# Two-layer hybrid decoder on eight cores: the order of the first tile's loads, sines and query projection

**Trace summary.** How to read it: one execution, slowest core, us unless ns; L and a number is a source line. 1 busy time by engine, 2 the same in 40 slices (tenths; PEclk the granted TensorE clock), 3 DMA queues, 4 the chain that set the end, 5 groups by cost and what they waited for, 6 DMA issues and landing times.

```text
span 1868.5 us, 37176 instructions; the slowest of 8 cores (1863.0 to 1868.5 us)
## 1 busy us (share of the span) xinstructions
PE 1818.7 (97%) x11693; PEld 1047.1 (56%) x11728; DVE 1389.8 (74%) x2624; ACT 890.2 (48%) x1523; POOL 177.5 (9%) x167
## 2 busy tenths in 40 slices
PE   5999999999999999999998999999999999999999
PEld 3665555555555555555554755555575555555555
DVE  5877777775795959595977877877769686869694
ACT  3554353443362626262643644535435363636362
POOL 4211001012200000000113110110121000000000
PEclk9999999999999999999999999999999999999999
DMA  9963322408994030302964434232199821121102
GB/s 192 177 134 70 88 52 77 99 18 176 185 188 136 2 115 1 110 7 72 181 140 88 84 90 97 35 90 92 50 185 192 175 60 55 55 55 55 55 19 60
DMA packets 134285, 178.05 MB, mean 95 GB/s; under 512 B 36944, under 2 KB 103760, under 8 KB 134096
## 3 DMA queue, kind: packets, MB, share of 16 engines
q0 software_dynamic: 32000, 63.68, 21.6%
q1 hardware_dynamic: 100800, 111.30, 21.4%
q10 hardware_dynamic: 1296, 0.69, 0.2%
HBM read 197.88 MB, written 34.64 MB: 124 GB/s over the span
## 4 chain that ended last, share of the span: by engine, by line
PE 93%; DMA 3%; DVE 2%; issue 2%; ACT 1%; SPq 0%; DVEq 0%; POOL 0%; ACTq 0%; POOLq 0%
PE ps L679 34%; PE ps L630 17%; PE ps L692 17%; PE ps L664 6%; PE ps L648 6%; PE ps L486 3%; PE ps L499 3%; PE ps L513 2%; PE ps L616 2%; DMA Wq<-wq 1%; PE ps L536 1%; DMA qk<-qkn 1%; PE ps L550 1%; DVE th L1837 1%; DMA xA<-xw 0%
## 5 line engine op out<-in xcount | busy, mean ns | idle before, releaser
L679 PE MATMUL ps<-hF,Wup 128*128 128x438 bf16 (+3 forms) x3520 | 638.2, 342 | 0.0
L1869 DVE SCALAR_TENSOR_TENSOR acc<-ps,vecs_s,acc 128x436 f32<-128x436 f32 (+3 forms) x880 | 527.9, 654 | 31.3 <-ACT acc L1309 28.7
L1309 ACT ACTIVATE acc<-ps,vecs_s 128x436 f32<-128x436 f32 (+3 forms) x440 | 308.3, 702 | 428.4 <-PE ps L679 427.2
L679 PEld LDWEIGHTS ps<-hF,Wup 128*128 128x128 bf16 x3520 | 341.4, 97 | 293.5
L630 PE MATMUL ps<-hM,Wgp 128*128 128x384 bf16 (+3 forms) x2304 | 389.0, 313 | 1.0 <-ACT th L1299 1.0
L692 PE MATMUL ps<-gT,Wdn 128*128 128x436 bf16 (+3 forms) x1760 | 318.5, 341 | 0.0
L630 PEld LDWEIGHTS ps<-hM,Wgp 128*128 128x128 bf16 x2304 | 222.0, 98 | 121.7 <-issue 4.8
L692 PEld LDWEIGHTS ps<-gT,Wdn 128*128 128x128 bf16 x1760 | 170.0, 97 | 144.1 <-issue 0.5
L1837 DVE SCALAR_TENSOR_TENSOR th<-th,ps 128x384 f32<-128x384 f32 (+3 forms) x288 | 149.0, 519 | 102.3 <-PE ps L648 94.7
L1299 ACT ACTIVATE th<-ps 128x384 f32<-128x384 f32 (+3 forms) x288 | 131.0, 463 | 146.6 <-PE ps L630 101.8
L1887 DVE TENSOR_TENSOR xf<-ps,xf 128x436 f32<-128x436 f32 (+3 forms) x80 | 47.6, 597 | 155.2 <-PE ps L692 145.0
(11 more groups left out here) (152 smaller groups left out, 1498.1 us busy)
## 6 DMA issues: line engine op xcount, KB each, us to landing
Wup<-wup POOLq DMA_DIRECT2D x44, 512.0 KB, 30.2
Wgp<-wgp POOLq DMA_DIRECT2D x16, 1024.0 KB, 28.4
x<-xr SPq DMA_DIRECT2D x72, 192.0 KB, 2.1
Wdn<-wdn POOLq DMA_DIRECT2D x16, 704.0 KB, 64.4
xr<-xw SPq DMA_DIRECT2D x40, 192.0 KB, 5.0
xf<-x SPq DMA_DIRECT2D x32, 218.0 KB, 2.8
x<-xf SPq DMA_DIRECT2D x32, 218.0 KB, 2.1
xf<-x SPq DMA_DIRECT2D x32, 205.0 KB, 3.8
```

The lines of the kernel that those rows point to most:

```text
L679: i = t.matmul(ps[:, b, 0:w], lhsT=m.Wup[j][:, gv, kc, :], rhs=m.hF[:, kc, 0:w], start=(kc == 0), stop=(kc == 7))
L1309: a.activation(out=m.acc[:, v % 3, gv, 0:w], in_=ps[:, (2 * v + gv) % 5, 2:2 + w], func=AF.Identity, scale=m.vecs[:, l, 62 + ch * 3 + 2:62 ...
L1869: v.scalar_tensor_tensor(out=acc, in0=ps[:, (2 * q + gv) % 5, k:k + w], scalar=m.vecs[:, l, 62 + ch * 3 + k:62 + ch * 3 + k + 1], in1=acc, ...
```

**Old kernel.**

| | us |
|---|---|
| median of 3 runs | 1869.32 |
| lowest, highest | 1868.43, 1893.95 |
| the profiled execution's own time | 1869.52 |
| its span on the slowest core (core 0) | 1868.5 |
| spans of the other cores | 1863.0 to 1867.5 |
| TensorE busy | 1818.7 (97%) |
| VectorE busy | 1389.8 (74%) |
| ScalarE busy | 890.2 (48%) |
| GpSimd busy | 177.5 (9%) |

**Computes.**

```python
for l in range(DEPTH):                                   # DEPTH 2, x: (2, 8192, 1024) f32
    h = rms_norm(x, norm1[l])
    z = h @ w_in[l]
    x_pool, q, k, v, u_s, v_s, gates = jnp.split(z, splits, axis=-1)   # 256|512|128|128|256|256|3072

    y_a = pool_mixer(x_pool, w_pool[l], pool_scale[l]) @ w_proj_a[l]

    q = apply_rope(rms_norm(q.reshape(B, S, N_Q_HEADS, HEAD_DIM), q_norm[l]), cos, sin)
    k = apply_rope(rms_norm(k.reshape(B, S, N_KV_HEADS, HEAD_DIM), k_norm[l]), cos, sin)
    v = v.reshape(B, S, N_KV_HEADS, HEAD_DIM)
    y_b = swa_attention(q, k, v, sinks[l]) @ w_proj_b[l]         # window 128, blocks of 128

    y_c = spatial_gating(u_s, v_s, w_s[l], b_s[l], sgu_v_norm[l]) @ w_proj_c[l]

    g = jax.nn.sigmoid(gates.astype(jnp.float32)).astype(x.dtype).reshape(B, S, N_BRANCHES, D_MODEL)
    merged = g[:, :, 0] * y_a + g[:, :, 1] * y_b + g[:, :, 2] * y_c
    x = x + merged @ w_out[l]

    h = rms_norm(x, norm2[l])
    up = causal_dwconv(h @ w_up[l], conv_w[l], conv_b[l])        # D_FF 2816, width 3
    gate, val = jnp.split(up, 2, axis=-1)
    x = x + (jax.nn.silu(gate) * val) @ w_down[l]
```

**Change tried.** Three things in the opening of the first layer. SyncE waits for the queries' weights before it issues the second tile's x, and issues the small constants of the second layer and of the gating bias behind it; ScalarE's queue keeps only the rotary inputs, the first layer's vectors and its rows. ScalarE takes all eight squares and the root of the first norm first, then the first layer's exponential of the sinks, then the two sines; the second layer's exponential of the sinks stands behind the second norm's squares. TensorE projects the queries of block 2 ahead of the pool inputs of the blocks 0 and 1.

```diff
--- before.py
+++ after.py
@@ -250,6 +250,7 @@
         self.d_cp = sem("d_consts_pool")
         self.d_ct = sem("d_rope_inputs")
         self.d_cv = sem("d_vectors")
+        self.d_cr = sem("d_rows_first_layer")
         self.d_cs = sem("d_consts_act")
         self.d_ab = sem("d_pool_matrices")
         self.d_pb = sem("d_pool_matrices_first_tile")
@@ -714,9 +715,9 @@
         kv(0, 2)
         warm(0, 8)
         tr(0, 0)
+        q(0, 2)
         pool_in(0, 0, 0)
         pool_in(0, 0, 1)
-        q(0, 2)
         pool_in(0, 0, 2)
         tr(0, 1)
         warm(0, 16)
@@ -1318,24 +1319,17 @@
     a.dma_start(out=m.posi[:], in_=m.posw_d).then_inc(m.d_ct, 16)
     a.dma_start(out=m.invf[:], in_=m.invf_d).then_inc(m.d_ct, 16)
     a.dma_start(out=m.vecs[:, 0], in_=m.vecs_d[0]).then_inc(m.d_cv, 16)
-    a.dma_start(out=m.rows[:, 0], in_=m.rows_d[0]).then_inc(m.d_cs, 16)
-    a.dma_start(out=m.rows[:, 1], in_=m.rows_d[1]).then_inc(m.d_cs, 16)
-    a.dma_start(out=m.vecs[:, 1], in_=m.vecs_d[1]).then_inc(m.d_cs, 16)
-    a.dma_start(out=m.hv, in_=m.hv_d).then_inc(m.d_cs, 16)
-    for l in range(2):
-        a.dma_start(out=m.brep[:, l], in_=m.brep_d[l]).then_inc(m.d_cs, 16)
+    a.dma_start(out=m.rows[:, 0], in_=m.rows_d[0]).then_inc(m.d_cr, 16)
     a.wait_ge(m.v_ini, 1)
-    squares(n_mix(0, 0), 0, 6)
+    squares(n_mix(0, 0), 0, 8)
+    rsqrt(n_mix(0, 0), 2)
+    a.wait_ge(m.d_cr, 16)
+    a.activation(out=m.esink[:, 0, :], in_=m.esink[:, 0, :], func=AF.Exp).then_inc(m.a_ini, 1)
     a.wait_ge(m.v_ini, 12)
     a.activation(out=m.sinT[:], in_=m.trig[:, 2, :].rearrange("p (a b) -> p a b", a=NBLK), func=AF.Sin).then_inc(m.a_ini, 1)
     a.wait_ge(m.v_ini, 13)
     a.activation(out=m.cosT[:], in_=m.trig[:, 3, :].rearrange("p (a b) -> p a b", a=NBLK), func=AF.Sin).then_inc(m.a_ini, 1)
-    squares(n_mix(0, 0), 6, 8)
-    rsqrt(n_mix(0, 0), 2)
-    a.wait_ge(m.d_cs, 16 * 6)
-    for k in range(2):
-        a.activation(out=m.esink[:, k, :], in_=m.esink[:, k, :], func=AF.Exp).then_inc(m.a_ini, 1)
-    a.wait_ge(m.a_ini, 4)
+    a.wait_ge(m.a_ini, 3)
 
     def first_tile():
         v_copy(0, 0)
@@ -1363,6 +1357,8 @@
         exp(0, 2, 0)
         squares(n_mix(0, 1), 7, 8)
         exp(0, 2, 1)
+        a.wait_ge(m.d_cs, 16 * 5)
+        a.activation(out=m.esink[:, 1, :], in_=m.esink[:, 1, :], func=AF.Exp).then_inc(m.a_ini, 1)
         log(n_mix(0, 1), 1)
         at(0, 1)
         root(n_mix(0, 1))
@@ -1895,7 +1891,7 @@
 
     norm0(0)
     v.memset(m.Vaug[:], 1.0).then_inc(m.v_lay, 1)
-    v.wait_ge(m.a_ini, 4)
+    v.wait_ge(m.a_ini, 3)
 
     def first_tile():
         weigh(0, 0)
@@ -1934,6 +1930,8 @@
         vgate_normed(0, 0)
         mask(0, 3, 0)
         mask(0, 3, 1)
+        v.wait_ge(m.a_ini, 4)
+        v.wait_ge(m.d_cs, 16 * 5)
         sgu_bias(0, 0)
         sgu(0, 0)
         pv(0, 3)
@@ -2495,8 +2493,14 @@
         if l == 0:
             load_x0(0)
             y.wait_ge(m.a_mn, 8)
+            y.wait_ge(m.d_q, 16)
             for half in range(2):
                 load_xn(n_mix(0, 1), x0, tile_start(0, 1), half)
+            y.dma_start(out=m.rows[:, 1], in_=m.rows_d[1]).then_inc(m.d_cs, 16)
+            y.dma_start(out=m.vecs[:, 1], in_=m.vecs_d[1]).then_inc(m.d_cs, 16)
+            y.dma_start(out=m.hv, in_=m.hv_d).then_inc(m.d_cs, 16)
+            for k in range(2):
+                y.dma_start(out=m.brep[:, k], in_=m.brep_d[k]).then_inc(m.d_cs, 16)
             y.wait_ge(m.v_h, 8 * (n_mix(l, 1) + 1))
             load_xr(l, 0)
         for tau in range(NMT):
```

**Effect.** About level: a run takes 0.4% more time than it did.

| | before | after |
|---|---|---|
| median of 20 runs, us | 1869.22 | 1878.91 |
| lowest, us | 1867.82 | 1874.91 |
| the profiled execution's own time, us | 1869.52 | 1877.54 |
| span of its slowest core, us | 1868.5 (core 0) | 1876.5 (core 6) |
| granted TensorE clock, mean of the cores | 0.997 to 0.998 | 0.994 to 0.997 |

The ratio of after to before is 1.004, with a 95% interval of 1.0023 to 1.0057: the kernel became slower by about 7.5 us (0.004 of 1869). The undisturbed medians are 1869.0 us (15 executions) and 1877.2 us (12), a difference of 8.2 us.

A forecast was written before the change was run, and what follows sets the result against it. It took opening TensorE to be short of weights, with DMA engines full from 9 us. 6.0 us gained, less 1.3 for a table load and 0.4 for late x, gave 4.3 less: 1865.0 us, 8 in 10 between 1860.5 and 1869.3.

The forecast's parts named there:

- the 0.45 MB of constants: Opening DMA: about 0.45 MB of constants share the full engines with the queries' weights and the second tile's x.
- The landing of x: Second tile's x, asked for near 26 us: at half the bandwidth its second part lands near 42, ScalarE wants it near 39.
- the 0.4 us taken: Cost of late x: ScalarE wants it near 39 us but has about 3 us idle just behind, so 0.4 us.
- The opening: First tile's start: earlier first projection, no wait for Wq and a filled wait for ScalarE, together 6.0 us gained.
- 3.2 us up to the first projection: First projection, which started at 24.38 us behind Wkv, starts near 21.2: 3.2 us gained.
- 1.5 for Wq: TensorE's 1.52 us wait for Wq in the opening goes.
- 1.3 for the gap behind it: The third block's queries, put ahead of the pool projections, fill TensorE's 1.29 us wait for ScalarE.
- The 1.4 MB taken out of the way: Opening DMA: roughly 1.4 MB less ahead, some 6 us at 180 to 220 GB/s; Wq lands near 26 us, Wkv near 21.
- the sines' 1.4 us: First norm: the sines (0.71 us each), moved behind the root, release the norm 1.4 us sooner.
- The added table load: First exponentials: sines between functions of another table bring a 1.28 us load, for which TensorE's second scores wait; 1.3 given back.
- The other side that the forecast named: Second tile: x lands near 48 us, ScalarE's queue stands still, the second norm slips with it, for 1871 us.

**Why the forecast of 4.3 us less was wrong.**

**The main cause.** The change made the kernel 7.5 us slower by the ratio of 1.004, 8.2 us by the medians of the undisturbed executions (1869.0 and 1877.2), because five small constants, 0.45 MB, were put into the same queue behind the second tile's x, while ScalarE waits for all five, from 59 us on (core 6), ahead of the logarithm of the second norm. The last of them landed between 58.9 and 65.6 us on the eight cores. The wait stopped ScalarE for 2.5 to 6.5 us on the eight cores, and TensorE behind it for 3.3 to 7.3, where it had waited 1.0. With only that wait and the exponential behind it moved to a later place, all loads left as changed, the kernel took 0.9994 of the time before (interval 0.9968 to 1.002), 0.7 us more by the undisturbed medians: nearly the whole loss was gone. That kernel also lets VectorE wait for the exponential later; but TensorE's long wait names ScalarE's copy `attnT`, right behind the logarithm, as its end.

**The step that failed** is one that the forecast did not have. It named the 0.45 MB of constants only as bytes taken out of the way. It didn't ask when they would land now, nor who waits for them, although the diff writes a wait for all five in front of the logarithm. The numbers to see it were in the trace: x had taken 21.4 us to land, and the weights behind Wq keep the engines full past 80 us, so x issued near 26 us, as forecast, could be expected near 48. At x's own rate (1.57 MB in 21.4 us) the 0.45 MB behind it are 6 us more, an estimate of 54 us; the logarithm, at 57.9 us in the kernel before (core 0), was to come some 4 us sooner. No margin was left. The exponential that the wait guards is used in the second layer, hundreds of microseconds away.

**The landing of x was mis-sized.** The forecast had x asked for near 26 us and its second part in at 42, at half the bandwidth. It was asked for at 28.6 and landed near 52: 1.57 MB (1536 KB) in 23.2 us are 68 GB/s, where the core moved 197 GB/s from 28.6 to 51.8 us. The row from the kernel before already had the right number, 21.4 us under the same competition. The Trainium skill says in "DMA: Bandwidth & Descriptors", section on queues, rings and completion order, that an engine goes round-robin between the queues that have work, a packet at a time. This case's trace agrees that neither queue starves the other, but the share of x was about a third of the bytes and not half.

**What late x did.** On core 6 ScalarE stood 6.1 and 6.9 us for it, and not the 0.4 us taken. It passed 3.4 us on to TensorE. After that wait and the next, of 1.7 us for the exponentials behind their table load, the queries of block 3 ran at the lower clock, 8 products in 3.48 us instead of 1.89. As means of the eight cores, TensorE in the changed kernel was 5.2 us ahead of the kernel before at the transposes of block 1 and 0.5 us behind it at the first product with Wu (55.1 against 54.6). So late x, with the table load, used up the lead; it is a small part of the loss. In the kernel before, x made late by itself gave a ratio of 0.9997 (0.9969 to 1.0025), which can't tell 0 from 4 us; but all nine undisturbed executions (1873.35 to 1875.99 us) lay above all 23 of the kernel before on that chip (1869.89 to 1873.20), 2.4 us apart in the median. There TensorE was 2.7 us ahead at the transposes and 4.3 behind at the first product with Wu, though part of this can be the difference of the chips.

**The opening was nearly right in size, and partly by luck.** The forecast had 6.0 us by earlier Wkv and Wq, an earlier norm, and the queries of block 2 moved up; it was 5.2 us (42.1 to 36.9). Its three terms were 3.2 us up to the first projection, 1.5 for Wq and 1.3 for the gap behind it; as means of the eight cores they were 1.9, 1.8 and 1.5. The first was too large: the wait for Wkv, read off core 0, was that core's alone, and on the seven others the first projection waited for `hM`, before and after. The 1.4 MB taken out of the way are also 6.4 to 7.8 us at the 180 to 220 GB/s that the forecast names, and not 6; the queries' weights landed 5.2 us sooner after their issue (17.6 us against 22.8), on core 6 against core 0, and 3.6 sooner on core 6 alone (21.2 before). And the norm came sooner by 1.6 us (`hM` from 20.2 to 18.6) for another reason than the sines' 1.4 us. On core 6 ScalarE had its squares done by 14.5 us, but TensorE's two last sums stood behind a fixed run of 24 products of ones until 16.35, and they had started at 16.45 before. What came out of the path was the table load of 1.28 us ahead of the logarithm: with no sine between them, squares and logarithm use the same table. That 1.28 us is so near to the forecast's 1.4 is chance.

**The added table load was right.** The sines between the exponentials brought a load of 1.28 us ahead of the first exponentials; TensorE's wait there grew on core 6 from 0.48 to 1.68 us, by 1.2. The Trainium skill's page "ScalarE: Activation LUTs", under what a table load costs, gives about 1283 ns for the load and about 1380 ns more for a drain. The load agrees with the trace, 1.28 us; a drain does not show here: the copy ahead of the load ends at 42.58, the load runs from 42.60 to 43.88, and the exponential starts at 43.90.

**The clock was left out.** Where TensorE stood for 3.4 and 4.4 us, its granted clock fell from 1.00 to 0.50, from 2.4 to 1.2 GHz; the mean was 0.81 in 35 to 45 us and 0.77 in 60 to 75. The first fall cost the 1.6 us by which the eight products above were longer. The second cost about 1.3 us on core 6: block 2's products with the values start 4.7 us late (63.98 against 59.32 on that core before) and block 3's transposes, next but two, 5.9 us late (67.61 against 61.66). With the wait for the constants moved away the clock in 60 to 75 us was 1.00.

**And a delay handed on.** The third tile's x is asked for only when the second norm has been applied. In the changed kernel its squares came late enough for TensorE to wait 1.9 us for them, 0.3 in the kernel before. The 4.4 us wait (1.0 before), the 1.3 us of clock and these 1.9 us are 3.4, 1.3 and 1.6 us more, 6.3 of the 6.8 us that core 6 loses between the first product with Wu (56.32, before 55.01) and the first with Wout (135.15, before 127.08).

**The other side that the forecast named** was late x, with ScalarE's queue standing still and 1871 us. The queue did stand still, and for longer for x than for the constants. For late x alone the size was near: 1869 and the 2.4 us measured are 1871.4. It is not what made 1877 of it: with all changes and x late, but no early wait for the constants, the kernel was 0.7 us slower than before, and the wait brings 7.5 more.

**What each part is worth.** By the undisturbed medians, each uncertain by a microsecond or so: the new order of compute with all loads as before cost 2.0 us; the five constants behind x, with x asked for at 16 us, then gained 2.7; x behind the queries' weights cost 1.4 on top of that (with the wait for the constants moved away), and the wait brought the other 7.5 (here the two ends are from two chips). The best of these, x early and the constants behind it, took 0.9981 of the time before (0.9958 to 1.0004), 0.7 us less by the medians; whether that is a true gain is open. It still pays for the new order: from block 1's transposes to the first product with Wu it needs 14.7 us, the kernel before 12.5. The constants moved back with the old order kept would, by this sum, gain some 2.7 us; no run shows it.

**What to carry to other kernels.**

When a load is moved back, write down its new landing time and the first instruction of each engine that waits for it, also for the smallest loads: in a queue it lands after everything ahead of it, and a wait for the last of five constants costs as much as one for a matrix. Take the landing time from a row measured under the same competition and not from a share of the bandwidth. An operation whose result is needed much later, such as the second layer's exponential of the sinks, should not stand with its wait ahead of one that another engine is waiting for.

**What the runs showed of the hardware.**

- A queue's landing times under competition stayed where they were when the load was moved: the two parts of x took 21.4 and 12.5 us behind an issue at 15.7 us (core 0), and 22.7 and 11.4 us behind one at 28.6 (core 6).
- Small loads behind a large one in one queue landed later than it: the two of 128 KB took 10.9 us in ScalarE's queue, behind other small loads only (core 0), and 26.6 us behind 1.5 MB of x in SyncE's (core 6).
- TensorE's waits of 3.4 and 1.7 us were followed by matmuls at half speed, at a granted clock of 0.50: 8 products of 512 columns in 3.48 us instead of 1.89, and behind the wait of 4.4 us 16 products of 65 columns in 1.04 us instead of 0.64.
- Squares and the logarithm shared one table load once the sines stood elsewhere: 1.28 us less ahead of the root, the same more ahead of the first exponentials. The load began 0.02 us behind the operation before it, and the next began 0.02 us behind the load.
